# Attention steps that run on across the boundary between two chunks of a gated DeltaNet

### What does this kernel compute?

```python
def step(state, xs):                       # gated DeltaNet, chunk by chunk
    u_i, w_i, q_i, k_i, a_i, gl_i = xs
    v_new = u_i - jnp.einsum('bhcd,bhde->bhce', w_i, state)
    o_i = jnp.einsum('bhcd,bhde->bhce', q_i, state) + jnp.einsum('bhij,bhje->bhie', a_i, v_new)
    state = state * gl_i[..., None, None] + jnp.einsum('bhcd,bhce->bhde', k_i, v_new)
    return state, o_i
...
o_dn = rmsnorm(o_dn.astype(x.dtype), g_dn_out) * jax.nn.silu(z_dn.reshape(B, S, DN_HEADS, DN_DV))
...
for w, d in DIL_PAIRS:                     # (128, 1), (512, 4), (2048, 16)
    s = jnp.einsum('bdnqhe,bdnkhe->bdnhqk', qb, kk) * (E ** -0.5) + b
    m = jnp.max(s, axis=-1, keepdims=True)
    pr = jnp.exp(s - m)
    o = jnp.einsum('bdnhqk,bdnkhe->bdnqhe', pr, vv) / den
```

### What does the change do?

The steps are counted through: step 0 of a chunk follows step 11 of the one before as step 1 follows step 0. Slots 12 and 13 are gone from the end of a chunk; their work is done in slots 0 and 1 of the next chunk, and behind the last chunk in two slots of their own. With that the output's mean square and its root move from the end of a chunk into the next one, behind TensorE's slot 0, and ScalarE's roots for the next chunk's keys and queries move ahead of the output's square and copy. In the next chunk VectorE's slot 0 comes ahead of the scaling of keys and queries, TensorE's gate rows (`rows_done`) and what hangs on them move behind slot 1, and ScalarE copies the turned keys before it computes the decay `E`.

```diff
--- before.py
+++ after.py
...
             act.sem_inc(o_kept, 1)
-            def slot(c, par, j):
-                if j % 4 == 0 and j < STEPS:
+            def copies(c, par, j):
+                n = c * STEPS + j
+                if j % 4 == 0 and c < NC:
                     v = j // 4
                     act.wait_ge(v_turned, c * UNITS + (v + 1))
                     act.activation(vtok[v][:, par, :], bank(TURNS), ACT.Copy).then_inc(v_copied, 1)
-                if 1 <= j <= STEPS:
-                    i = j - 1
-                    act.wait_ge(turned, c * STEPS + j)
-                    if i >= 2:
-                        act.wait_ge(pv_done, c * STEPS + (i - 1))
+                if 1 <= n <= NC * STEPS:
+                    i = (j - 1) % STEPS
+                    act.wait_ge(turned, n)
+                    if n >= 3:
+                        act.wait_ge(pv_done, n - 2)
                     act.activation(keys_seen(eT[:, i % 2, :], i), keys_seen(bank(TURNS), i), ACT.Copy).then_inc(eT_copied, 1)
-                if j < STEPS:
+
+            def exponents(c, par, j):
+                n = c * STEPS + j
+                if c < NC:
                     v, hs = step_heads(j)
-                    act.wait_ge(max_done, c * STEPS + (j + 1))
-                    if j >= 2:
-                        act.wait_ge(turned, c * STEPS + (j - 1))
-                    for n, h in enumerate(hs):
+                    act.wait_ge(max_done, n + 1)
+                    if n >= 2:
+                        act.wait_ge(turned, n - 1)
+                    for i, h in enumerate(hs):
                         nm, dn = AH * HD + h, AH * HD + AH + h
-                        m = act.activation(keys_seen(e[:, j % 2, :], j)[:, n, :], keys_seen(s[:, j % 2, :], j)[:, n, :], ACT.Exp,
+                        m = act.activation(keys_seen(e[:, j % 2, :], j)[:, i, :], keys_seen(s[:, j % 2, :], j)[:, i, :], ACT.Exp,
                                            bias=uo[v][:, nm:nm + 1], accum_out=uo[v][:, dn:dn + 1])
                     m.then_inc(exp_done, 1)
+            def slot(c, par, j):
+                copies(c, par, j)
+                exponents(c, par, j)
+
+            def output_root(c):
+                act.wait_ge(msq_done, c + 1)
+                act.activation(orr[:, :], bank(3), ACT.Sqrt, bias=eps[:, 0:1]).then_inc(oroot_done, 1)
+
             def chunk(c, par, first=False, more=True):
-                slot(c, par, 0)
+                copies(c, par, 0)
+                if not first:
+                    output_root(c - 1)
+                exponents(c, par, 0)
+                slot(c, par, 1)
                 act.wait_ge(g_diff_done, c + 1)
                 act.activation(gd[:, :], gd[:, :], ACT.Abs).then_inc(abs_done, 1)
                 act.activation(egr[:, :], bank(3), ACT.Exp).then_inc(egr_done, 1)
+                act.wait_ge(kq_turned, c + 1)
+                act.activation(knT[:, :], bank(0), ACT.Copy).then_inc(knT_copied, 1)
                 act.wait_ge(abs_done, c + 1)
                 act.activation(E[:, :], gd[:, :], ACT.Exp, scale=-1.0).then_inc(e_done, 1)
-                slot(c, par, 1)
-                act.wait_ge(kq_turned, c + 1)
-                act.activation(knT[:, :], bank(0), ACT.Copy).then_inc(knT_copied, 1)
                 act.activation(qnT[:, :], bank(1), ACT.Copy).then_inc(qnT_copied, 1)
                 slot(c, par, 2)
...
                 if more:
                     square(c + 1, 1)
+                    roots(c + 1)
                 act.wait_ge(o_done, c + 1)
                 act.activation(osq[:, :], bank(2), ACT.Square).then_inc(osq_done, 1)
...
                     act.wait_ge(o1_done, c)
                 act.activation(o_raw[:, :], bank(2), ACT.Copy).then_inc(o_kept, 1)
-                slot(c, par, 12)
-                if more:
-                    roots(c + 1)
-                act.wait_ge(msq_done, c + 1)
-                act.activation(orr[:, :], bank(3), ACT.Sqrt, bias=eps[:, 0:1]).then_inc(oroot_done, 1)
-                slot(c, par, 13)
             square(0, 0, True)
...
             chunk(NC - 2, 0)
             chunk(NC - 1, 1, more=False)
+            copies(NC, 0, 0)
+            output_root(NC - 1)
         @block.tensor
...
                 pe.wait_ge(qkv_loaded[v][par], (c - par) * 8 + 16)
-                if v:
-                    pe.wait_ge(eT_copied, c * STEPS + (4 * v - 1))
+                wait_at_least(pe, eT_copied, c * STEPS + (4 * v - 1))
                 for n in range(4):
                     m = pe.transpose(col(bank(TURNS), n), qkv[v][:, par, (8 + n) * P:(9 + n) * P], ident)
...
             def score_pair(c, par, j):
                 v = j // 4
-                if j >= 2:
-                    pe.wait_ge(biased, c * STEPS + j)
+                wait_at_least(pe, biased, c * STEPS + j)
                 for n in range(2):
                     for unit, half in halves(par, j):
...
             def turn(c, par, j):
                 pe.wait_ge(exp_done, c * STEPS + (j + 1))
-                if j == 0:
-                    pe.wait_ge(v_copied, c * UNITS + 1)
-                elif j % 4 == 3 and j < STEPS - 1:
+                if c == 0 and j == 0:
+                    pe.wait_ge(v_copied, 1)
+                elif j % 4 == 3 and c * STEPS + j < NC * STEPS - 1:
                     pe.wait_ge(v_copied, c * UNITS + (j // 4 + 2))
                 else:
...
             def slot(c, par, j):
-                if j % 4 == 0 and j < STEPS:
+                if j % 4 == 0 and c < NC:
                     unit_start(c, par, j // 4)
-                if j < STEPS and j % 2 == 0:
+                if j % 2 == 0 and c < NC:
                     score_pair(c, par, j)
                 if j >= 2:
                     values(c, par, j - 2)
-                if 1 <= j <= STEPS:
+                elif c:
+                    values(c - 1, 1 - par, STEPS + j - 2)
+                if j and c < NC:
                     turn(c, par, j - 1)
+                elif j == 0 and c:
+                    turn(c - 1, 1 - par, STEPS - 1)
             def turn_raw(c, n):
...
                 m.then_inc(kq_raw_turned, 1)
+            def mean_squares(c):
+
+                pe.wait_ge(osq_done, c + 1)
+                pe.wait_ge(s_upd, c + 2)
+                pe.matmul(bank(3), ones_mean[:, :], osq[:, :], start=True, stop=True).then_inc(msq_done, 1)
+
             def chunk(c, par, more=True, begun=False):
                 if not begun:
                     slot(c, par, 0)
+                if c:
+                    mean_squares(c - 1)
+                pe.wait_ge(o_kept, c + 1)
+                for h in range(HEADS):
+                    m = pe.transpose(col(bank(2), h), raw[:, 8 + h, :], ident)
+                m.then_inc(raw_turned, 1)
+                slot(c, par, 1)
                 pe.wait_ge(oroot_done, c + 1)
                 pe.wait_ge(gbc_done, c + 1)
...
                     m = pe.matmul(col(bank(3), h), col(gbc[:, :], h), triu, start=True, stop=True)
                 m.then_inc(rows_done, 1)
-                pe.wait_ge(o_kept, c + 1)
-                for h in range(HEADS):
-                    m = pe.transpose(col(bank(2), h), raw[:, 8 + h, :], ident)
-                m.then_inc(raw_turned, 1)
-                slot(c, par, 1)
                 pe.wait_ge(k_scaled, c + 1)
                 for h in range(HEADS):
...
                     m = pe.matmul(col(bank(3), h), col(kdec[:, :], h), col(vnew[:, :], h), start=True, stop=True)
                 m.then_inc(s_done, 1)
-                slot(c, par, 12)
-                pe.wait_ge(osq_done, c + 1)
-                pe.wait_ge(s_upd, c + 2)
-                pe.matmul(bank(3), ones_mean[:, :], osq[:, :], start=True, stop=True).then_inc(msq_done, 1)
-                slot(c, par, 13)
             turn_raw(0, 0)
...
             chunk(NC - 2, 0)
             chunk(NC - 1, 1, False)
+            slot(NC, 0, 0)
+            mean_squares(NC - 1)
+            slot(NC, 0, 1)
         @block.vector
...
             dve.tensor_tensor(betag[:, :, :], beta[:, :, :], egc[:, :, :], ALU.mult).then_inc(betag_done, 1)
             def slot(c, par, jj, j):
-                if j < STEPS:
+                n = c * STEPS + j
+                if c < NC:
                     v, hs = step_heads(j)
                     if j % 4 == 0:
                         dve.wait_ge(uo_free, c * UNITS + (v + 1))
                         dve.wait_ge(bias_loaded[v], 32 if v < 2 else 16)
-                    dve.wait_ge(step_scored, c * STEPS + (j + 1))
-                    if j >= 2:
-                        dve.wait_ge(exp_done, c * STEPS + (j - 1))
+                    dve.wait_ge(step_scored, n + 1)
+                    if n >= 2:
+                        dve.wait_ge(exp_done, n - 1)
                     if v == 2:
                         table = bias_own[:, :].rearrange("p (h k) -> p h k", h=AH)
...
```

(19 more changed lines are left out.)

### What did one profiled run look like?

How to read it: one execution, slowest core, us unless ns; L and a number is a source line. 1 busy time by engine, 2 the same in 40 slices (tenths; PEclk the granted TensorE clock), 3 DMA queues, 4 the chain that set the end, 5 groups by cost and what they waited for, 6 DMA issues and landing times. The chain is left out here.

```text
span 3557.1 us, 62973 instructions
## 1 busy us (share of the span) xinstructions
PE 3271.5 (92%) x25026; PEld 3096.2 (87%) x25026; DVE 2232.2 (63%) x2828; ACT 1473.3 (41%) x3046; POOL 1459.8 (41%) x903
## 2 busy tenths in 40 slices
PE   8899999977898888886978999999999899999997
PEld 7899999946777777766967999999999899999997
DVE  6554122164666666667849999999988444334665
ACT  5111122135666666653324444454444344433332
POOL 3011111002222222222306988988887355555232
PEclk9999999968999999997989999999999999999999
DMA  3224344376333343316444563654433456465221
GB/s 120 64 69 76 106 161 161 133 209 169 90 95 93 95 102 92 103 51 197 134 154 133 174 198 115 201 178 146 152 115 103 160 176 195 161 211 183 93 83 70
DMA packets 304802, 473.24 MB, mean 133 GB/s; under 512 B 62830, under 2 KB 250414, under 8 KB 287232
## 3 DMA queue, kind: packets, MB, share of 16 engines
q1 hardware_dynamic: 304584, 470.21, 42.3%
HBM read 342.08 MB, written 161.50 MB: 142 GB/s over the span
## 5 line engine op out<-in xcount | busy, mean ns | idle before, releaser
L78 PE MATMUL gu_ps<-gu_xhi,gu_whi 128*128 128x344 f32 x1848 | 598.3, 324 | 18.3 <-DVE gu_xlo L2562 14.6
L80 PE MATMUL gu_ps<-gu_xlo,gu_whi 128*128 128x344 f32 x1848 | 594.2, 322 | 0.0
L79 PE MATMUL gu_ps<-gu_xhi,gu_wlo 128*128 128x344 f32 x1848 | 590.6, 320 | 0.0
L2403 POOL TENSOR_TENSOR gu_wlo<-gu_wsum,gu_whi 128x512 fp32r<-128x512 f32 x264 | 418.7, 1598 | 93.5 <-ACT gu_whi L2429 93.5
L78 PE MATMUL pa_proj<-pa_h_hi,pa_whi 128*128 128x412 f32 x1160 | 409.1, 353 | 32.3 <-DVE pa_h_lo L409 16.2
L79 PE MATMUL pa_proj<-pa_h_hi,pa_wlo 128*128 128x412 f32 x1160 | 408.6, 352 | 0.0
L80 PE MATMUL pa_proj<-pa_h_lo,pa_whi 128*128 128x412 f32 x1160 | 407.1, 351 | 0.0
L78 PEld LDWEIGHTS gu_ps<-gu_xhi,gu_whi 128*128 128x128 f32 x1848 | 349.3, 189 | 22.9 <-DVE gu_xlo L2562 13.9
L2906 POOL TENSOR_TENSOR pe_wlo<-down_w,pe_whi 128x1408 fp32r<-128x1408 f32 x76 | 256.5, 3386 | 250.1 <-ACT pe_whi L2941 250.0
L79 PEld LDWEIGHTS gu_ps<-gu_xhi,gu_wlo 128*128 128x128 f32 x1848 | 349.9, 189 | 0.4
L80 PEld LDWEIGHTS gu_ps<-gu_xlo,gu_whi 128*128 128x128 f32 x1848 | 349.1, 189 | 0.0
(11 more groups left out here) (397 smaller groups left out, 7750.6 us busy)
## 6 DMA issues: line engine op xcount, KB each, us to landing
gu_w<-in_w_gate_up SPq DMA_DIRECT2D x66, 1024.0 KB, 5.6
down_w<-in_w_down SPq DMA_DIRECT2D x78, 704.0 KB, 4.1
scratch_at<-pa_work SPq DMA_DIRECT2D x24, 1024.0 KB, 5.6
pb_qkv<-scratch_at SPq DMA_DIRECT2D x32, 768.0 KB, 6.0
scratch_a<-gu_row SPq DMA_DIRECT2D x110, 172.0 KB, 5.7
out_new_cache_k<-in_cache_k SPq DMA_DIRECT2D x8, 2046.0 KB, 11.5
out_new_cache_v<-in_cache_v SPq DMA_DIRECT2D x8, 2046.0 KB, 11.1
pa_w<-in_w_in SPq DMA_DIRECT2D x29, 512.0 KB, 5.8
```

The source lines that it names most:

```text
L78: pe.matmul(out, w_hi, a_hi, start=first, stop=False)
L79: pe.matmul(out, w_lo, a_hi, start=False, stop=False)
L80: return pe.matmul(out, w_hi, a_lo, start=False, stop=last)
L2403: pool.tensor_tensor(w_lo[:, i, :], w_piece(W_PIECES[i], par), w_hi[:, i, :].bitcast(F32), ALU.subtract).then_inc(w_lo_done, 1)
```

### How fast was the old version?

| what | value |
|---|---|
| time, median of 3 runs | 3561.45 us (3557.69 to 3568.66) |
| the profiled execution, its own time | 3559.36 us |
| its span in the profile | 3557.1 us |
| TensorE products busy, whole span | 3271.5 us (92%) |
| VectorE, ScalarE, GpSimd busy, whole span | 2232.2, 1473.3, 1459.8 us |
| 1257 to 1305 us, one chunk: PE, DVE, ACT, POOL busy | 42.65, 31.36, 31.32, 12.72 of 48 us |
| ScalarE's copy that begins the output's norm (line 889), 16 times | first at 873.4, last at 1589.7 us |
| granted TensorE clock from 1257 to 1305 us | 1.00 of full speed |

### Did it help?

The kernel now needs 0.92% more time.

The changed kernel takes 3592.39 us (median of 4 runs, 3587.94 to 3595.55) beside 3562.89 us for the kernel before in the same comparison: a ratio of 1.0092, 95% interval 1.0075 to 1.0108, or 29.5 us more. It is slower.

A forecast was written before the change was run, and what follows sets the result against it. The prediction took TensorE's single in-order stream to set the pace; a 0.7 us delay at each of 15 chunk boundaries summed to 10 us more, giving 3571 us, 8 in 10 between 3560 and 3583.

The forecast's parts named there:

- the shared slots win nothing: At chunk boundaries: no work is removed; the turn of step 0 starts at about 1263.4 instead of 1263.61 us.
- the order costs 0.7 us per boundary: At each chunk boundary: row products, 0.9 us of issue, now stand behind the wait, less 0.2 us: 0.7 us later.
- the step by which the first Gram product (keys with keys) comes only 0.7 us later in every period: On TensorE after each boundary: first Gram product 0.7 us later, the delay carried in order into the next chunk.
- the term that the sum had: Over the 15 chunk boundaries: 0.7 us of delay each, 10 us in all.
- The other side: At 15 boundaries: ScalarE chain 1.5 us shorter gives about 12 us back, 3549 us; faster by over 0.3% had 0.13.

### Why was the prediction right in direction and wrong in size?

The forecast was 3571 us in a range of 3560 to 3583, 10 us slower, with 0.44 for slower by over 0.3%. The changed kernel took 3592.39 us against 3562.89 us, 29.5 us or 0.92% slower (interval 0.75 to 1.08%).

**The main cause.** At each boundary between chunks TensorE waits for ScalarE's exponents of the first attention step, whatever is done with the slots; the step's transposes (its "turn") come right behind this wait. The change takes the DeltaNet's gate-row products, 0.9 us of issue that used to fill part of this wait, and puts them behind it. That lengthens the wait from 1.53 to 2.36 us and pushes 0.9 us of work behind it, which costs 0.75 us in each of 15 periods, 11 us. And from the third period on TensorE's granted clock falls to half for some 3.4 us once per period, 1.5 us each and 20 us in the profiled execution: nine times right behind the longer wait, four times elsewhere; in the kernel before it never did. With only the row products put back ahead of the wait the changed kernel is level with the kernel before (ratio 0.9996, interval 0.9986 to 1.0007). With only the row products moved, and no slots shared, the kernel before becomes as slow as the changed one (1.0094, interval 1.0077 to 1.0112).

**Right: the shared slots win nothing.** The prediction said that no work is removed and that the ScalarE chain (table load for the square root, output's square and copies, output root, table load for the exponential) would let the first turn start 0.2 us earlier at best. Measured from the start of the eight state products (`kdec`) to the turn of step 0, it is 1284.91 - 1276.58 = 8.33 us after and 1263.61 - 1255.17 = 8.44 us before: 0.1 us earlier. The table loads took 1.28 us each, as in the kernel before. The Trainium skill, "ScalarE: Activation LUTs", section "What ACT_TABLE_LOAD costs", gives about 1283 ns, and the trace agrees. The Trainium skill adds there some 1380 ns of drain to a switch; the trace does not show it, since the exponents start 0.02 us after the load ends (1283.77 against 1282.47 + 1.28 us).

**Right: the order costs 0.7 us per boundary.** The forecast was 0.9 us of row products behind the wait, less the 0.2 us by which the wait ends earlier. In the profiled execution the first two periods, at full clock, are 48.53 and 48.55 against 47.79 us, 0.75 us more; with the wait filled by 16 spare transposes the full-clock periods are 48.53 to 48.55 us. Over 15 boundaries that is 11 us, the 10 us of the prediction.

**Wrong: the step by which the first Gram product (keys with keys) comes only 0.7 us later in every period.** It took the products behind the wait at their durations before, at a granted clock of 1.00, and did not ask what the longer wait does to the clock. At the boundary of 1285 us the first Gram product starts 14.5 us after the state products begin (1291.08 - 1276.58), where it was 12.1 us (1267.27 - 1255.17): 2.4 us later, not 0.7. The 1.7 us between are the products from the rows to the next scores at half clock. The missing term is 1.5 us for each of 13 stretches of low clock, 20 us, more than the term that the sum had. Filling the wait with 16 spare transposes showed where nine of them come from: the nine behind a boundary went away, without any product of the chunk changing its place, and the loss fell from 0.92 to 0.45%.

**The other side did not come.** The case for faster needed the ScalarE chain 1.5 us shorter than added up; it came out within 0.1 us of the sum (the exponents start 6.53 us after the first table load begins, 6.6 by the forecast).

**Open.** Why the low clock falls behind the boundary in nine periods and some 11 us ahead of the next one in four others was not settled. At that second place, behind the inversion of the triangular matrix, TensorE's two waits of 0.5 us are the same in all five kernels. Falls followed them in the three with periods of 48.5 us and more (four of 16 times after the change, four with the wait filled, two with only the row products moved), and in neither of the two with periods of 47.8 to 47.9 us. So the length of a wait does not decide alone; that the length of the period has a part in it is a guess that no run tests. Nor does any run show that a wait of 1.53 us is safe: the kernel before repeats the same boundary, 12.1 us from state products to Gram product in 14 of its 15, so its 15 boundaries are nearly one trial.

### What carries over to other kernels?

Work that stands ahead of a wait in an in-order stream is free as long as it fits into the wait; moved behind it, it costs about its issue time, and the wait grows by as much (here 0.9 us of issue, moved with the slots not shared: 0.90 us per period at full clock, and 0.95 us of wait). Merging slots does not shorten a boundary when another engine's chain (here ScalarE's two table loads) decides when it ends. Where a change lengthens a wait of TensorE or the period around it, price the products behind it at half clock too, and read the granted clock in fine slices: the busy share alone shows slowed products as work.

### What did the runs show of the hardware?

A wait of 1.53 us before the turn at every boundary left the granted clock at 1.00 through the whole stage; with waits of 2.36 and 2.48 us it fell to 0.50 in most periods, but not behind every wait (the two boundaries at 1287 and 1337 us of the kernel with only the rows moved have the same 2.48 us, one with the fall and one without). A wait of 0.5 us was followed by a fall in some periods of three kernels and in none of two others. Each fall cost 1.4 to 1.6 us, and nothing but these two levels showed: four transposes took 0.60 or 1.06 us. The Trainium skill, "TensorE: Matmul & The Clock Gate", section "Part 1: The HAM clock gate", says that the gate knows only full and half rate; the trace agrees, with 1.00 and 0.50 in slices that lie wholly at one level. Transposes of an identity that nobody reads were enough to do away with the fall behind the boundaries.
